# Rows of every streamed weight chunk stored in transposed order in DRAM

### Which function is being tuned?

```python
h = x @ w_in[l]
a_q, a_k, a_v, b_q, b_kv, b_g, m_q, merge = jnp.split(h, split_at, axis=-1)
o_a = diff_attention(...); o_b = nsa_attention(...); o_m = memory_attention(...)
up = jnp.einsum('btnc,ncd->btnd', jnp.stack([o_a, o_b, o_m], axis=2), w_branch[l])
y = jnp.sum(sigmoid(merge) * up, axis=2) @ w_out[l]
x = layer_norm(ALPHA * x + y, ln1_g[l], ln1_b[l])
x = layer_norm(ALPHA * x + peer_ffn(x, peer_wq[l], peer_keys[l], u_tab, v_tab), ln2_g[l], ln2_b[l])
```

### What does the change do?

Each 128-row chunk is stored as 8 x 16 rows. Partition p = 8*o + i is now stored at row 16*i + o of its chunk, and the transfer reads it back through a pattern of three levels (o, i, w), so that partition p gets the same data as before. Two neighbouring partitions lie 16 rows (147,456 bytes) apart in DRAM, where they lay one row (9,216 bytes) apart. The chunk's size, the padding of its rows and everything in SBUF stay.

```diff
-                sp.dma_start(ring[n % RING], stream[n, :, 0:HW]).then_inc(s_ring[n % RING], 16)
+                sp.dma_start(ring[n % RING], stream[n, :, :, 0:HW].rearrange("i o w -> o i w")).then_inc(s_ring[n % RING], 16)
...
-    stream = np.zeros((SLOTS, P, PITCH), np.float32)
+    stream = np.zeros((SLOTS, 8, 16, PITCH), np.float32)
     for n, (name, i) in enumerate(STREAM):
-        stream[n, :, 0:HW] = parts[name][i]
+        stream[n, :, :, 0:HW] = parts[name][i].reshape(16, 8, HW).transpose(1, 0, 2)
```

### What did one profiled run look like?

How to read it: one execution, slowest core, us unless ns; L and a number is a source line. 1 busy time by engine, 2 the same in 40 slices (tenths; PEclk the granted TensorE clock), 3 DMA queues, 4 the chain that set the end, 5 groups by cost and what they waited for, 6 DMA issues and landing times.

```text
span 781.8 us, 6265 instructions; the slowest of 8 cores (778.6 to 781.8 us)
## 1 busy us (share of the span) xinstructions
PE 523.2 (67%) x2737; PEld 181.9 (23%) x2737; DVE 146.5 (19%) x279; ACT 57.9 (7%) x121; POOL 99.7 (13%) x72
## 2 busy tenths in 40 slices
PE   0589899989997989978898678566531000256565
PEld 0134333323333523324344021002210000000000
DVE  0000001000101061102020000000407999700001
ACT  0001201001020020012013000001001000000000
POOL 0000000000000000000000000000232888732100
PEclk9999999999999999989899565556655555565555
DMA  8999999999999999999999999999999999999993
GB/s 261 343 337 337 338 345 340 358 334 342 338 342 333 340 342 341 333 334 332 342 344 342 324 341 343 341 342 334 334 340 345 336 342 334 338 342 341 333 331 133
DMA packets 36809, 259.35 MB, mean 332 GB/s; under 512 B 4356, under 2 KB 5162, under 8 KB 5546
## 3 DMA queue, kind: packets, MB, share of 16 engines
q1 hardware_dynamic: 25920, 187.44, 70.5%
q0 software_dynamic: 9216, 67.11, 25.2%
q10 hardware_dynamic: 1646, 4.40, 1.7%
HBM read 257.89 MB, written 0.26 MB: 330 GB/s over the span
## 4 chain that ended last, share of the span: by engine, by line
DMA 69%; PE 20%; POOL 6%; DVE 2%; issue 2%; ACT 1%; SPq 0%; POOLq 0%
DMA raw_ring<-in_stream 55%; DMA raw_ring<-in_v_tab,work 15%; PE ps L588 12%; POOL raw_ring L365 4%; PE ps L566 3%; POOL main L365 2%; PE ps L724 1%; PE ps L937 1%; PE ps L760 1%; PE ps L672 1%; ACT main L379 1%; PE ps L877 0%; PE ps L575 0%; PE ps L925 0%; PE ps L618 0%
## 5 line engine op out<-in xcount | busy, mean ns | idle before, releaser
L588 PE MATMUL ps<-raw_ring,work 128*128 128x512 f32 x448 | 213.6, 633 | 22.6 <-DMA raw_ring<-in_stream 22.4
L566 PE MATMUL ps<-raw_ring,main 128*32 128x512 f32 x832 | 131.7, 733 | 42.1 <-DMA raw_ring<-in_stream 40.8
L937 PE MATMUL ps<-raw_ring,main 128*32 128x512 f32 x208 | 47.8, 1016 | 118.9 <-DVE main L1204 89.9
L588 PEld LDWEIGHTS ps<-raw_ring,work 128*128 128x128 f32 x448 | 88.2, 202 | 145.7 <-issue 117.4
L365 POOL DMA_INDIRECT main<-in_u_tab,work x9 | 16.6, 1849 | 575.5 <-DVE work L1162 559.3
L379 ACT ACTIVATE main<-ps 128x512 f32<-128x512 f32 (+7 forms) x61 | 28.7, 500 | 395.3 <-PE ps L588 117.9
L1200 DVE CUSTOM_DVE_ANT_0 main<-raw_ring,main 128x2048 f32<-128x2048 f32 x23 | 52.7, 2293 | 3.3
L566 PEld LDWEIGHTS ps<-raw_ring,main 128*32 128x32 f32 x832 | 21.1, 118 | 127.6 <-DMA raw_ring<-in_stream 86.9
L937 PEld LDWEIGHTS ps<-raw_ring,main 128*32 128x32 f32 x208 | 5.3, 138 | 160.2 <-DVE main L1204 90.3
L925 PE MATMUL ps<-raw_ring,main 128*32 128x256 f32 x256 | 25.8, 553 | 24.8 <-DMA raw_ring<-in_stream 19.5
L365 POOL DMA_INDIRECT raw_ring<-in_v_tab,work x26 | 36.9, 1421 | 32.9 <-PE ps L937 29.5
(11 more groups left out here) (171 smaller groups left out, 237.9 us busy)
## 6 DMA issues: line engine op xcount, KB each, us to landing
raw_ring<-in_stream SPq DMA_DIRECT2D x176, 1024.0 KB, 30.4
work<-in_x_t SPq DMA_DIRECT2D x2, 1024.0 KB, 9.7
main<-in_mem_t ACTq DMA_DIRECT2D x1, 2048.0 KB, 20.2
main<-in_keys_t ACTq DMA_DIRECT2D x1, 1024.0 KB
main<-main ACTq DMA_DIRECT2D x24, 32.0 KB, 8.7
main<-in_packed SPq DMA_DIRECT2D x1, 503.0 KB, 19.6
raw_ring<-in_v_tab,work POOLq DMA_INDIRECT x26, 40.3
main<-in_gates ACTq DMA_DIRECT2D x1, 384.0 KB, 11.9
```

Of the source, the lines that this page charges most:

```text
L566: last = pe.matmul(ps[ROWS * j:ROWS * (j + 1), bank, :], rows_t, w[:, BAND * j:BAND * (j + 1)], start=first, stop=final)
L588: last = pe.matmul(ps[:, 2 + t, :], x_of[:, 4 * (i % 4) + c, t * P:(t + 1) * P], w[:, c, :], start=i % 4 + c == 0, stop=i % 4 == 3 and c == 3)
L937: last = pe.matmul(ps[ROWS * j:ROWS * (j + 1), 0, :], spread[:, m, :], nest[g % NEST][:, BAND * j:BAND * (j + 1)], start=m == 0, stop=m == ...
```

### How fast was the old version?

| | before |
|---|---|
| time, median of 3 (lowest, highest) | 779.1 us (778.51, 779.87) |
| the profiled execution's own time | 783.62 us |
| its span (slowest core; all cores 778.6 to 781.8) | 781.8 us |
| TensorE busy | 523.2 us (67%) |
| VectorE, ScalarE, GpSimd busy | 146.5, 57.9, 99.7 us |
| moved by DMA | 259.35 MB in 36,809 packets, mean 332 GB/s |

### What happened to the run time?

New time over old: 1.237, so slower.

The changed kernel takes 988.6 us (median of 9 runs, 959.92 to 1006.49) against 779.3 us (777.64 to 779.9): slower, ratio 1.237, 95% interval 1.234 to 1.240.

What follows compares the result with a forecast made beforehand. The prediction took DMA transfers, mainly the weight stream, to bound the kernel. Its sum was 176 times the change of one chunk's transfer, put at zero, with issues hidden: 779.0 us, range 772.0 to 792.0.

Steps and rivals of the forecast that it cites:

- The stream's transfers bound the kernel: Weight stream: DMA is 69% of the last-ending chain, the stream alone 55%; 176 chunks at about 3.1 us make about 542 us.
- That change is zero: One chunk's transfer: change put at zero, because expert gathers of 8 KB rows run at 341 and 336 GB/s.
- Only the DRAM address of each row moves: Stream transfers: bytes, partitions written and 8 KB per partition stay; neighbouring partitions become 147,456 bytes apart in place of 9,216.
- The rate looks like that of the engines and not of the addresses: Stream and gathers: similar rates taken as the engines' own, so moved addresses change a chunk's transfer by zero.
- The issue may double and stays hidden: SyncE's queue: 0.33 us an issue, even doubled far under 3.1 us and hidden behind the ring of eleven slots.
- The other side: Stream: engines meet in fewer memory banks or pattern cut unevenly; 3% on 542 us, 16 us, so 795 us; slower 0.29.
- The mirror: Stream: old spacing already costs a little; a steady 344 GB/s would save some 6 us, 773 us; faster 0.25.

### Why was the prediction wrong?

The prediction was 779.0 us, no change; the changed kernel took 988.6 us.

**The main cause.** The loss comes from how the 128 rows of a chunk are grouped in the transfer, and with that (as inferred below) dealt out to the 16 DMA engines. It doesn't come from where the rows lie in DRAM. Read as 16 blocks of 8 rows, the chunk's transfer fell from 340 to about 235 GB/s; the last of the 176 chunks was issued 204.9 us later, and the span grew by 205.0 us. The same transposed storage with 32 blocks of 4 rows, three levels and all, took 780.7 us (ratio 0.9994, 0.9978 to 1.0009). The kernel of before, with nothing changed but that each chunk goes in two transfers of 64 partitions, took 970.1 us, and its slowest core ran at 233 GB/s from 60 to 100 us; in two transfers of all 128 partitions, with half of each row, it took 797.2 us.

**How it works, as far as it is known.** Shown by the runs: neither the DRAM spacing does it (781.0 us with neighbours 16 rows apart in a plain pattern, 978.5 us with the 16-block pattern over nearly the old addresses) nor the three levels. Nor is the memory's rate used up: two neighbouring cores took 235 and 233 GB/s at one time in the changed kernel, where in the kernel before they took 340 and 339. And the trace shows that every packet is slow: from 60 to 100 us no row of 8 KB took under 534 ns on the slowest core, where most took 309 ns before. Inferred: with 16 steps outermost each engine takes one block, eight neighbouring partitions; two engines at a time then write through one way into SBUF and take turns (568 ns, the median, is 1.8 times 309 ns), and the clash lasts as long as the engines keep step. That last part would account for cores that climb from about 240 to 342 or 352 GB/s in mid-stream, for one execution in which cores took 877.8 to 986.8 us, and for runs from 960 to 1006 us where before all lay within 2.3 us. Which engine wrote which row isn't in these traces, so that the clash is at SBUF stays an inference.

The Trainium skill names such a way. Its page "SBUF — State Buffer", section "Door 1: The DMA port swizzle", lists 16 ports into SBUF and has partitions 0 to 63 reach only eight of them, with an asymptote of 218 GB/s. With transfers of 64 partitions the slowest core held 231 to 238 GB/s until 800 us, somewhat above that figure, and other cores reached over 320, so for a stream of alternating halves the measurement sets no such limit. By the page "DMA: Bandwidth & Descriptors", section "The descriptor swizzle", a transfer over 128 partitions is dealt out in groups of four, two groups to an engine, so that each engine has a port for itself. Worked out from that port table, a block of eight neighbours lies on two ports, each also used by another block. The run with 32 blocks, back at 343 GB/s, fits this; no run here shows the ports themselves.

**The points, one by one.**

- *The stream's transfers bound the kernel; the sum is 176 times the change of one chunk's transfer.* Right, and it is why the loss came through whole. A chunk of 1.049 MB at 233 GB/s takes 4.5 us in place of 3.1, 1.4 us more, which over 176 would be about 250 us. On the slowest core it was 205 us, since its own rate rose to 244 to 296 GB/s in the second half of the stream.
- *That change is zero, as the gathers take rows from places decided by the data at 336 to 341 GB/s, as fast as the stream.* This step failed: the term was put at nothing and measured 205 us over the 176 chunks, 1.2 us each. The gathers did show that DRAM addresses matter little, and the run that changed only the spacing bears that out (1.0021). But it was taken to mean that the transfer as a whole was unchanged. "Only the DRAM address of each row moves" was false: the new pattern also grouped the rows in another way, and a split of the same rows into 32 blocks and not 16 removes the loss.
- *The rate looks like that of the engines and not of the addresses.* Not the addresses is right; the engines' own rate is wrong. With 64-partition transfers core 6 gathered at 420 GB/s from 660 to 760 us, all eight cores running, while core 7 streamed at 231. In the changed kernel core 2 gathered at 421 from 890 to 920 us, when core 3 had ended at 884.2 us and cores 0 and 1 still ran. So a core goes past 340 when the core next to it takes less; that the two share a memory is inferred from this. The Trainium skill, "HBM Reference", section "Specifications (TRN2)", gives about 358 GB/s a core with both cores of a pair at work and about 425 alone; the traces agree with both roughly (338 to 341, and 421).
- *The issue may double and stays hidden.* Right: 0.535 us in place of 0.328 at the median with 32 blocks, at no cost. In the changed kernel it was 0.964 us, still far under the 4.5 us of a transfer.
- *The other side: engines meet in the memory's banks, or the pattern is cut unevenly over them; 3% of the stream's 542 us, 795 us in all.* The pattern's cut was rightly named as the risk. But the runs that varied the DRAM addresses speak against the banks. The engines were busy 1.02 on average and on the slowest core all packets slowed alike, which is not what an uneven cut would show. The size came from nothing in the rows: it was 205 us, 38% of 542 us, not 3%. The top of the range, 792 us, left out even the 795; nothing in the trace of before bounded this, and the range should have said so.
- *The mirror: the old spacing already costs a little, 773 us.* Not borne out: 16 rows between neighbours in the plain pattern took 0.2% more and not less.

TensorE's matmuls grew as well (those of the projections of all tokens from 633 to 716 ns, at a granted clock of 0.80 in place of 0.93 from 60 to 100 us). But the chain that ended last holds less of TensorE than before, 13% of 986.8 = 128 us against 20% of 781.8 = 156 us, so this isn't where the time went.

### What carries over to other kernels?

A transfer's access pattern does more than name addresses. Here 16 blocks of 8 rows and 32 blocks of 4, both transposed and both three levels deep, ran at 233 and 343 GB/s from 60 to 100 us. When a change adds a level to either side, ask which partitions are written at one time, keep all 128 in the transfer, and try an outermost count of 32 beside one of 16. Don't cut a steady stream into halves by partitions; it cost 189 us here. A DMA share of 1.0 with fewer GB/s means that packets take longer, not that issues are missing: look at how long single packets take, and whether all of them or a few are slow. A rate that differs from core to core under one program is a hint that timing matters, as when engines clash.

### What did the runs show of the hardware that wasn't expected?

- Rows 147,456 bytes apart are read as fast as rows 9,216 bytes apart (338 against 340 GB/s from 60 to 100 us), in the plain pattern.
- The loss is not steady. In one execution of the kernel with 64-partition transfers cores took 806.1 to 999.7 us, all running the same program on as many bytes.
- A three-level pattern costs SyncE 0.535 us an issue against 0.328 us, even where it costs the kernel nothing.
- A core reached 420 GB/s while one other streamed at 231, all eight still running, where no core passed 361 in any slice of the kernel before.
- In the kernel before and with 32 blocks of 4, most rows of 8 KB took 309 ns and a fifth took over 400 ns. With 16 blocks of 8 and with transfers of 64 partitions all took 506 to 839 ns on the core that ended last (from 60 to 100 us).
